# One projection block moved beside another, squares summed on VectorE, fillers laid anew

### Which function is being tuned?

```python
mod = jnp.dot(jax.nn.silu(c), w_ada[l]) + b_ada[l]
sh1, sc1, g1, sh2, sc2, g2 = jnp.split(mod[:, None, :], N_MOD, axis=-1)
h = rmsnorm(x, g_mix[l]) * (1 + sc1) + sh1
z = jnp.dot(h, w_in[l])
zq, zk, zv, zu, gq, gk, gv, gg, ga = jnp.split(z, split_idx, axis=-1)
...
x = x + g1 * jnp.dot(mix, w_out[l])
h2 = rmsnorm(x, g_ffn[l]) * (1 + sc2) + sh2
gate, up = jnp.split(jnp.dot(h2, w_gu[l]), 2, axis=-1)
x = x + g2 * jnp.dot(jax.nn.silu(gate) * up, w_down[l])
```

### What does the change do?

- `kvu0` leaves the start of the second stage. Its panels stand right behind those of `wide0`, two of each in each of three groups of 16 modulation panels, and the last two of each at the end of the first stage. Its own tile sums in bank 7, its second in the free columns of the bank of `wide0`'s sample tile. `wide0` is taken out of the banks once `kvu0` is done.
- The first stage has nine modulation blocks instead of ten; the blocks shared with VectorE move by one.
- The first eight modulation blocks alternate between banks 5 and 6, and are turned in the bank in which they were summed.
- VectorE adds up the squares of x, and TensorE sums over partitions once instead of 16 times. The norm comes at panel 6 instead of 8.
- Fillers: the work of the small steps counts half, and six modulation panels stand ahead of the output projection instead of two.
- VectorE and ScalarE take a panel's small steps first, then the split of the panel five ahead (before: the split of the one four ahead first); VectorE's modulation share comes last.

```diff
-ADA_SHARED = ADA[10:18]
+ADA_SHARED = ADA[9:17]
+N_H = 8
...
-        if group >= 0 and at in WIDE_AFTER:
-            out.append(("wide0", 4 // PK * group + WIDE_AFTER.index(at)))
+        if 0 <= group < 3 and at in FIRST_AFTER:
+            out += [(b, 4 // PK * group + FIRST_AFTER.index(at)) for b in FIRST]
+    out += [(b, i) for i in (6, 7) for b in FIRST]
...
-    work = [(x, 0) for x in whole("kvu0", "kvu1", *WIDE[1:])]
+    work = [(x, 0) for x in whole("kvu1", *WIDE[1:])]
...
-    work += [(x, steps[n + 1]) for n, x in enumerate(OWN[:N_IN])]
+    work += [(x, steps[n + 1] // 2) for n, x in enumerate(OWN[:N_IN])]
...
-N_FIRST, WIDE_AFTER = 10, (9, 13)
-BEFORE_OUT, COVER = 2, 8
+FIRST = ("wide0", "kvu0")
+N_FIRST, FIRST_AFTER = 9, (9, 13)
+BEFORE_OUT, COVER = 6, 8
...
+OWN_BANK = ("kvu0", 0)
+WITH_SAMPLE = ("kvu0", 1)
+RING = [x for x in ACC if x != OWN_BANK]
...
-RAW, HIS, AHEAD = 9, 6, 4
+RAW, HIS, AHEAD = 9, 6, 5
...
-        _at = max(_at, (_n - 2, 1) if _n <= LAST["wide0"] else (_n - AHEAD, 0))
+        _at = max(_at, (_n - 2, 1) if _n <= LAST["kvu0"] else (_n - AHEAD, 1))
...
+        if use == OWN_BANK:
+            return PB[:, 7, :]
+        return PB[:, RING_AT[use] % N_ACC, 196 if use == WITH_SAMPLE else 0:NB]
+
+    def ada_bank(x):
+        return PB[:, 5 + (x % 2 if x < N_H else 0), :]
...
-    NORM_AT = KT // 2
+    SUM_AT, NORM_AT = 5, 6
...
-            panel_done(a, n)
+            panel_done(a, LAST["kvu0"] if b == "wide0" else n)
...
+        for k in range(1, KT):
+            if k > 1:
+                d.wait_ge(S["ss_add"], k - 1)
+            d.wait_ge(S["square_a"], (k + 1) // 2)
+            d.wait_ge(S["square_g"], k // 2 + 1)
+            first = SA[:, 0:PRIOR] if k > 1 else SQ[0][:, :]
+            d.tensor_tensor(SA[:, 0:PRIOR], first, SQ[k % 4][:, :], ALU.add).then_inc(S["ss_add"], 1)
...
-            if n + AHEAD in DVE_PANELS:
-                ada_part(n + AHEAD)
             if n == NORM_AT:
...
             for x in SPLIT_AT.get((n, 1), ()):
                 lo(x)
+            if n + AHEAD in DVE_PANELS:
+                ada_part(n + AHEAD)
...
-            if i == first and x:
+            if i == first and 2 <= x <= N_H:
+                e.wait_ge(*side_sem(f"turn{x - 2}"))
+            elif i == first and x > N_H:
                 e.wait_ge(S["ada_rows"], x)
...
-            e.matmul(acc_bank(("ss", 0))[:, 0:PRIOR], cst("ones"), SQ[k % 4][:, :], start=(k == 0), stop=(k == KT - 1))
...
+            e.matmul(acc_bank(("ss", 0))[:, 0:PRIOR], cst("ones"), SA[:, 0:PRIOR], start=True, stop=True)
...
-            if n < NORM_AT:
-                sum_x(2 * n)
-                sum_x(2 * n + 1)
+            if n == SUM_AT:
+                sum_x()
```

More of the change, by code:

```diff
@@ L196, with acc_earlier @@
 ACC_AT = {x: n for n, x in enumerate(ACC)}
+OWN_BANK = ("kvu0", 0)
+WITH_SAMPLE = ("kvu0", 1)
+RING = [x for x in ACC if x != OWN_BANK]
+RING_AT = {x: n for n, x in enumerate(RING)}
+def acc_earlier(use):
+    n = RING_AT.get(use, 0) - N_ACC
+    return None if n < 0 or use == WITH_SAMPLE else RING[n]
 def acc_engine(use):
@@ L219 @@
 for _k, _b in enumerate(WIDE):
-    beside(LAST[_b] + (1 if _k < 3 else 0), f"fold{_k}")
+    beside(LAST[_b] + (4, 1, 1, 0)[_k], f"fold{_k}")
 for _k, _steps in STEPS.items():
@@ L234 @@
 SIDE_N = {s: n for n, s in enumerate(SIDE)}
+H_TURNS = [f"turn{x}" for x in range(N_H)]
+SIDE_RING = [s for s in SIDE if s not in H_TURNS]
 def side_engine(step):
@@ L358, in program @@
     SQO = sb("SQO", [P, KT, OWN_N])
+    SA = sb("SA", [P, PRIOR + OWN_N])
     RS = sb("RS", [P, PRIOR + OWN_N])
@@ L425, in program @@
         "const_in c_in b_g1_in b_g2_in gate_w_in late_in xtok_in gfin_in cs_zero c_silu ones_made ada_sum hs_zero h_sample fold_made ga_ones used sampled w_hi w_lo w_lo_pool "
-        "square_a square_g square_own ss_mm rstd1 xn mod_added mod_done h_scaled aff_own aff1 h_hi h_lo ada_rows "
+        "square_a square_g square_own ss_add ss_own ss_mm rstd1 xn mod_added mod_done h_scaled aff_own aff1 h_hi h_lo ada_rows "
         "acc_act acc_dve side_mm side_act side_dve "
@@ L444, in acc_bank @@
     def acc_bank(use):
-        return PB[:, ACC_AT[use] % N_ACC, :]
-    ADA_BANK = 5
+        if use == OWN_BANK:
[3 more added lines that the diff above has]
+        return PB[:, 5 + (x % 2 if x < N_H else 0), :]
     def side_bank(step):
-        return PB[:, 6 + SIDE_N[step] % 2, :]
+        if step in H_TURNS:
+            return ada_bank(H_TURNS.index(step))
+        return PB[:, 6 + SIDE_RING.index(step) % 2, :]
     def low(n):
@@ L536, in _ @@
             if k >= 4:
-                g.wait_ge(S["ss_mm"], k - 3)
+                g.wait_ge(S["ss_add"], max(k - 4, 1))
             g.tensor_tensor(SQ[k % 4][:, :], XP[:, k, 0:PRIOR], XP[:, k, 0:PRIOR], ALU.mult).then_inc(S["square_g"], 1)
-        g.wait_ge(S["ss_mm"], KT)
+        g.wait_ge(S["ss_add"], KT - 1)
         g.memset(GA[:, :], 1.0).then_inc(S["ga_ones"], 1)
@@ L665, in rows @@
                 side_done(a, side_of_ada(x - 1))
-            copy(RWS[:, :], PB[:, ADA_BANK, :], "ada_rows")
+            copy(RWS[:, :], ada_bank(x), "ada_rows")
         def squares():
@@ L674, in squares @@
                 if k >= 4:
-                    a.wait_ge(S["ss_mm"], k - 3)
+                    a.wait_ge(S["ss_add"], max(k - 4, 1))
                 copy(SQ[k % 4][:, :], XP[:, k, 0:PRIOR], "square_a", ACT.Square)
         def rms1():
-            a.wait_ge(S["ss_mm"], KT)
+            a.wait_ge(S["ss_mm"], 1)
             for t, c in enumerate((slice(0, PRIOR), slice(PRIOR, PRIOR + OWN_N))):
@@ L1181, in _ @@
         side.update({f"at{f}": lambda f=f: act_lo(f) for f in range(N_GU)})
+        for k in range(1, KT):
[5 more added lines that the diff above has]
+            d.tensor_tensor(SA[:, 0:PRIOR], first, SQ[k % 4][:, :], ALU.add).then_inc(S["ss_add"], 1)
+            if k == 1:
+                d.wait_ge(S["square_own"], 1)
+                d.tensor_reduce(SA[:, PRIOR:PRIOR + OWN_N], SQO[:, :, :].rearrange("p k t -> p t k"), AX_X, ALU.add)\
+                    .then_inc(S["ss_own"], 1)
         d.wait_ge(S["const_in"], 16)
@@ L1249, in ada_panel @@
                 at = n_of(b, i - 1 + j // PK) % RAW
-                mm = e.matmul(PB[32 * j:32 * j + 32, ADA_BANK, :], CS[:, PK * (i - 1) + j, :],
+                mm = e.matmul(ada_bank(x)[32 * j:32 * j + 32, :], CS[:, PK * (i - 1) + j, :],
                               RW[at][:, NB * (j % PK):NB * (j % PK) + NB], start=(i == first + 1),
@@ L1259, in ada_panel @@
                     c = slice(NB // 2 * (j // 2), NB // 2 * (j // 2) + NB // 2)
-                    mm = e.matmul(PB[32 * j:32 * j + 32, ADA_BANK, c], ON[:, j % 2, :],
+                    mm = e.matmul(ada_bank(x)[32 * j:32 * j + 32, c], ON[:, j % 2, :],
                                   AD[ADA_SHARED.index(b) % 2][:, j % 2, c], start=False, stop=True, skip_group_check=True)
@@ L1288, in sample @@
                 mm = e.matmul(acc_bank((b, SAMPLE))[32 * j:32 * j + 32, 0:half], HS[:, PK * i + k, :],
-                              RW[n % RAW][:, c:c + half], start=(i == 0), stop=(i == panels_of(b) - 1))
+                              RW[n % RAW][:, c:c + half], start=(i == 0), stop=(i == panels_of(b) - 1),
+                              skip_group_check=True)
             mm.then_inc(S["sampled"], 1)
@@ L1308, in w_panel @@
             for t in tiles_of(b):
[L1309 to L1312, removed]
+                if i == 0 and acc_earlier((b, t)):
+                    e.wait_ge(*acc_sem(*acc_earlier((b, t))))
                 if b in WIDE and t == SAMPLE:
@@ L1322, in w_panel, with sum_x @@
                     c = slice(width * j, width * j + width_t)
-                    first, last = k == 0, k == total - 1
+                    first, last = k == 0 and (b, t) != WITH_SAMPLE, k == total - 1
                     wh, wl = WH[SPLIT[n] % HIS][:, c], low(n)[:, c]
-                    e.matmul(out, h[:, k, cols], wh, start=first, stop=False)
-                    e.matmul(out, l[:, k, cols], wh, start=False, stop=False)
-                    mm = e.matmul(out, h[:, k, cols], wl, start=False, stop=last)
+                    e.matmul(out, h[:, k, cols], wh, start=first, stop=False, skip_group_check=True)
+                    e.matmul(out, l[:, k, cols], wh, start=False, stop=False, skip_group_check=True)
+                    mm = e.matmul(out, h[:, k, cols], wl, start=False, stop=last, skip_group_check=True)
             mm.then_inc(S["used"], 1)
[L1330 to L1334, removed]
-            e.matmul(acc_bank(("ss", 0))[:, 0:PRIOR], cst("ones"), SQ[k % 4][:, :], start=(k == 0), stop=(k == KT - 1))
-            mm = e.matmul(acc_bank(("ss", 1))[:, 0:OWN_N], cst("ones"), SQO[:, k, :], start=(k == 0),
-                          stop=(k == KT - 1))
-            mm.then_inc(S["ss_mm"], 1)
+        def sum_x():
+            e.wait_ge(S["ss_add"], KT - 1)
+            e.wait_ge(S["ss_own"], 1)
```

(18 more changed lines are left out.)

### What does the profiler show before the change?

How to read it: one execution, slowest core, us unless ns; L and a number is a source line. 1 busy time by engine, 2 the same in 40 slices (tenths; PEclk the granted TensorE clock), 3 DMA queues, 4 the chain that set the end, 5 groups by cost and what they waited for, 6 DMA issues and landing times.

```text
span 995.4 us, 11632 instructions; the slowest of 8 cores (983.9 to 995.4 us)
## 1 busy us (share of the span) xinstructions
PE 872.0 (88%) x4403; PEld 513.4 (52%) x4403; DVE 628.0 (63%) x738; ACT 486.1 (49%) x593; POOL 52.9 (5%) x55
## 2 busy tenths in 40 slices
PE   1966788999999888988969899999999999989985
PEld 0422455888888633434435454545555545545553
DVE  0144324676756674243569787878888888878785
ACT  1212113512221374235266476767666776766664
POOL 1200000000000202000015200000000000000000
PEclk9978887999999987997979999999999999999998
DMA  8899999987898895897799999999999999999994
GB/s 274 285 311 327 311 310 316 289 296 277 282 296 286 270 308 153 262 346 268 254 327 330 323 340 323 343 328 341 332 332 332 328 338 326 341 321 343 320 334 152
DMA packets 86450, 302.96 MB, mean 304 GB/s; under 512 B 9922, under 2 KB 12255, under 8 KB 86190
## 3 DMA queue, kind: packets, MB, share of 16 engines
q1 hardware_dynamic: 84650, 297.41, 90.2%
q0 software_dynamic: 1456, 4.57, 2.0%
q10 hardware_dynamic: 288, 0.23, 0.1%
HBM read 300.31 MB, written 1.93 MB: 304 GB/s over the span
## 4 chain that ended last, share of the span: by engine, by line
PE 56%; DMA 26%; DVE 7%; ACT 6%; issue 3%; POOL 1%; SPq 1%; ACTq 0%; DVEq 0%
DMA RW<-in_weights 26%; PE PB L1325 15%; PE PB L1326 13%; PE PB L1327 13%; PE PB L1250 5%; ACT WH L617 3%; DVE WL L890 2%; PE PB L1335 2%; PE PB L1288 1%; DVE AD L911 1%; PE PB L1524 1%; PE PB L1377 1%; PE PB L1385 1%; PE PB L1371 1%; DVE WX L890 1%
## 5 line engine op out<-in xcount | busy, mean ns | idle before, releaser
L617 ACT ACTIVATE WH<-RW 128x1024 fp32r<-128x1024 f32 (+2 forms) x376 | 384.9, 1031 | 280.9 <-DMA RW<-in_weights 276.4
L890 DVE TENSOR_TENSOR WL<-RW,WH 128x1024 fp32r<-128x1024 f32 (+1 forms) x338 | 414.2, 1237 | 145.7 <-ACT WH L617 141.8
L1325 PE MATMUL PB<-WH,H2H 128*68 128x512 f32 x352 | 143.1, 407 | 11.1 <-DVE WL L890 10.2
L1326 PE MATMUL PB<-WH,H2L 128*68 128x512 f32 x352 | 138.9, 395 | 0.0
L1327 PE MATMUL PB<-WL,H2H 128*68 128x512 f32 x352 | 138.9, 395 | 0.0
L1250 PE MATMUL PB<-RW,CS 128*32 128x512 f32 x640 | 94.3, 673 | 18.2 <-DMA RW<-in_weights 18.2
L1325 PE MATMUL PB<-WH,HH 128*128 128x388 f32 (+1 forms) x272 | 96.9, 356 | 0.0
L1326 PE MATMUL PB<-WH,HL 128*128 128x388 f32 (+1 forms) x272 | 94.2, 346 | 0.0
L1327 PE MATMUL PB<-WX,HH 128*128 128x388 f32 x256 | 88.8, 347 | 0.0
L1325 PEld LDWEIGHTS PB<-WH,H2H 128*68 128x68 f32 x352 | 48.6, 138 | 69.6 <-DVE WL L890 42.8
L1325 PE MATMUL PB<-WH,AH 128*68 128x512 f32 x176 | 71.5, 406 | 9.3 <-DVE WL L890 9.1
(11 more groups left out here) (239 smaller groups left out, 823.7 us busy)
## 6 DMA issues: line engine op xcount, KB each, us to landing
RW<-in_weights SPq DMA_DIRECT2D x520, 512.0 KB, 9.2
RW<-in_weights SPq DMA_DIRECT2D x32, 388.0 KB, 7.9
RW<-in_weights SPq DMA_DIRECT2D x16, 384.0 KB, 5.7
XP<-in_x_t SPq DMA_DIRECT2D x4, 896.0 KB, 14.0
XO<-in_x_own_t SPq DMA_DIRECT2D x1, 664.0 KB, 6.2
G<-in_b_g SPq DMA_DIRECT2D x1, 512.0 KB
SS<-in_gla_state POOLq DMA_DIRECT2D x1, 512.0 KB, 12.3
G<-in_b_g POOLq DMA_DIRECT2D x1, 512.0 KB, 8.3
```

What stands on the lines that cost most here:

```text
L617: a.activation(WH[s % HIS][:, 0:w], RW[n % RAW][:, 0:w], ACT.Copy).then_inc(S["w_hi"], 1)
L890: d.tensor_tensor(low(n)[:, 0:w], RW[n % RAW][:, 0:w], WH[s % HIS][:, 0:w].bitcast(F32), ALU.subtract)\
L1325: e.matmul(out, h[:, k, cols], wh, start=first, stop=False)
L1326: e.matmul(out, l[:, k, cols], wh, start=False, stop=False)
```

### How long did it take before?

| stretch, us | TensorE busy | VectorE busy | granted clock | DMA share | GB/s |
|---|---|---|---|---|---|
| 50 to 75 | 15.80 of 25 | 12.12 | 0.73 | 1.00 | 310 |
| 75 to 100 | 16.90 of 25 | 11.17 | 0.84 | 1.01 | 327 |
| 150 to 175 | 22.12 of 25 | 10.11 | 0.80 | 0.99 | 314 |
| 200 to 225 | 24.19 of 25 | 18.16 | 1.00 | 0.84 | 301 |
| 250 to 300 | 48.61 of 50 | 32.16 | 1.00 | 0.89 | 291 |
| 400 to 450 | 44.64 of 50 | 14.91 | 1.00 | 0.90 | 303 |
| 450 to 500 | 41.78 of 50 | 20.92 | 0.90 | 0.77 | 260 |
| 600 to 700 | 96.06 of 100 | 80.25 | 1.00 | 1.00 | 333 |

### What happened to the run time?

The edit hardly moved the run time (+0.35%).

The changed kernel took 1004.33 us against 1000.64 us for the kernel before (medians of 20 runs each). The ratio is 1.0035, 95% interval 1.0018 to 1.0051: slower by a third of a per cent, and outside the forecast range of 970 to 999 us. A few runs of each kernel were disturbed and lie far above the median; the ratio leaves them out.

What follows compares the result with a forecast made beforehand. Weight stream bounds before about 175 us and behind 500 us, TensorE between, with neither sole limit among small steps. -25 + 8 - 3 - 3 = -23 us, less 7 us not arriving: -16 us, at 984 us, range 970 to 999 us.

Steps and rivals of the forecast that it cites:

- 30 us for kvu0: Stretch bound by TensorE: kvu0's 96 products, 48 at 342 ns and 48 at 286 ns, leave it, 16.4 + 13.7 us.
- the prediction's 5 us for the modulation block: One modulation block moves into the stretch bound by TensorE: four pairs of panels at 0.99 us plus its turn, about 5 us.
- the bound stretch: The part where TensorE sets the pace, after about 175 us and before 500 us; predicted to lose about 25 us of TensorE.
- the fillers "as nought": The new fillers, along with the earlier steps, were counted as changing the time by nothing.
- TensorE idles 7 us of a group: Early stretch: 7 us idle in a 29.4 us group of 16 modulation panels, against 7.5 us for two kvu0 panels.
- 1 MB less: Early stretch, where the stream of weights sets the pace: it carries 1 MB less, -3 us.
- The tail, +8 us: Last four panels of wide0 and kvu0 come together without modulation behind; early stretch can't absorb everything free: 8 us charged.
- The squares, -3 us: Squares leave TensorE, 16 turns of 0.97 us; only what held the stream counts, 0.12 of 25 us: -3 us.
- The strongest way to be slower: Splits behind steps make TensorE wait for VectorE's low parts; joined wide0 and kvu0 hold buffers: 1008 us. Slower overall: 0.09.
- The other half of that way: The joined wide0 and kvu0 hold the ring of buffers, part of the way to end at 1008 us.
- a discount for what doesn't arrive: Stretch of small steps, where neither engine is the sole limit: 7 us of the 25 us gain taken off.

### Why was the prediction wrong?

**What set the outcome.** The kernel came out 3.5 us slower because the new fillers put 72 modulation panels instead of 52 among `wide1` to `wide3`, right behind the place that `kvu0`'s work had left. The stretch turned from TensorE's into the stream's: on the same core TensorE was busy 147.8 of 160 us from 185 to 345 us instead of 153.7, and the stream's share rose from 0.90 to 0.98. Behind it the fillers were missing and TensorE had to make up its work: from 385 to 465 us it was busy 73.6 of 80 us instead of 67.9, and the stream's share fell from 0.90 to 0.82. With the old filler rule put back alone the kernel took 995.3 us, a ratio to the kernel before of 0.9988 instead of 1.0035. With four of the six panels ahead of the output projection put back among the earlier blocks it went to 1011.3 us, a ratio of 1.0092. So of the two new filler rules it is counting the small steps half that costs once `kvu0` is moved, and the six panels ahead of the output projection hold it down. Nothing was there to pay for it, since the move of `kvu0` alone gave a ratio of 0.9988, with 1.0 within its interval (0.9971 to 1.0004).

**The step that failed first: 30 us for kvu0.** The prediction had the stretch bound by TensorE lose 30 us of `kvu0`'s products: their number (48 and 48) times the mean duration in the list of groups (342 and 286 ns). But these instructions overlap: in the timeline each lasts 0.34 us and the next starts 0.175 us after it, and the shorter ones start 0.12 us apart. The block takes 14 us. Take the prediction's 5 us for the modulation block that comes back from that, and the bound stretch loses 9 us of TensorE, not 25. The Trainium skill's page "Perfetto Trace Analysis", section "Identifying the Most-Contended Engine", says that matmul busy time is a poor measure of how near a kernel is to its limit, because pipelined instructions look smaller in the trace. That it misleads is so here, but the other way: a product's record is twice what the product costs. An estimate for 384 columns from the formula for a single matmul at the full clock in the Trainium skill's page "TensorE: Matmul & The Clock Gate", section "Back-to-back issue gap" (columns / 2.4 + 2.5 ns), is 162.5 ns. The trace has 175 ns between starts in a row of products.

**The step that failed second: the fillers "as nought".** The prediction counted the new fillers as nothing. They cost 4.7 us once `kvu0` was moved, and nothing that can be told from zero (ratio 0.9974 against 0.9986) with `kvu0` behind. The rule shares out the fillers by the columns of the work left. Counting the small steps half shifts panels to the front, and taking `kvu0` and its width out does the same a second time: 52 panels among the wide blocks become 58 by the move alone, 64 by the rule alone, 72 by both. That the cost needs both is only just clear of the noise (a difference of 0.0059 in the ratio, give or take an estimated 0.0057).

**"TensorE idles 7 us of a group, so the early stretch takes kvu0 up."** It took up almost nothing. Idle time from the first quarter of h to the end of `wide0` was 25.1 us before and 23.3 us after, while the stretch grew from 111.6 to 121.4 us. The room was there (two panels of `kvu0` need 3.5 us a group, not the 7.5 us of the prediction), but the stream set the pace, at a share of 0.95 to 1.00 from 50 to 150 us on the slowest core. So the panels were paid for in bytes: a group of 16 modulation panels with its share of `wide0` went from 29.5 to 32.9 us, and the last quarter of h came at 150.3 instead of 142.4 us, 7.9 us late. The prediction took 3 us off for 1 MB less in the early stretch. That holds for the whole first stage, but up to the last quarter of h the stream carries six panels of `kvu0`, 2.4 MB, more.

**The tail, +8 us.** The prediction charged 8 us because the last four panels of `wide0` and `kvu0` come together. They do, and they can only be multiplied when the last quarter of h is there: they landed at 156.7 to 160.4 us on the slowest core, TensorE was through them at 174.8 us, and the stream's share from 150 to 185 us was 0.74 instead of 0.985 (medians of eight cores), 8.6 us of stream time. So the size was about right, in part by luck, since it was set with durations of `kvu0` twice too long. Against the 9 us that the stretch bound by TensorE gains, that leaves next to nothing.

**The squares, -3 us.** About right in the trace, not confirmed by the whole time. The first quarter of h came 2.5 us earlier. With `kvu0` behind and the old fillers, so with squares on VectorE, alternating banks and the new order alone, the first copy out of the first gate block's bank came at 576.6 us instead of 579.6, but the ratio was 0.9986 with an interval of 0.9951 to 1.0021. With `kvu0` beside `wide0` and the old fillers the ratio was 0.9988 whether the squares were summed by VectorE in the new order or by TensorE in the old one. With the squares gone from it, TensorE waits for the stream there (busy 14.12 of 25 us with the stream at 1.00, from 25 to 50 us), so 15 us less work on it was worth some 3 us at most.

**The strongest way to be slower.** The prediction put it at the splits behind the small steps, and at 1008 us. With the old order put back alone the ratio was 1.0023 against 1.0035, with overlapping intervals: at most a small part. The other half of that way, that the joined `wide0` and `kvu0` hold the ring of buffers, did happen (the share of 0.74 above), but by itself the move didn't make the kernel slower.

**The sum again.** With a `kvu0` of 14 us: -9 for the bound stretch, +8 for the tail, -3 for 1 MB less, -3 for the squares is -7 us, and with a discount for what doesn't arrive about -5 us. Measured with the old fillers was -1.2 us, with -4.3 to +1.9 as its interval, so even the corrected sum is too hopeful by some 4 us. With the new ones +4.7 is added, and that is the outcome. The count of fillers by stretch would have warned of the rest.

**What stays open.** Two panels more among the wide blocks and two more up to `gg0`, four fewer at the end, cost 5.7 us, more than two panels' time in the stream. Whether that is the grouping (fours instead of twos) or VectorE's share in them wasn't separated. Nor was the 8 us that the stage up to `gq` takes longer with the same six fillers. In it, on core 2, TensorE waited 3.75 us for a panel to land and then 3.43 us for VectorE's part of a split, and ran at a granted clock of 0.50 from 370 to 380 us.

### What carries over to other kernels?

Cost a group of overlapping matmuls by the distance between their starts in the timeline, never by the mean duration; a factor of two is easily hidden. In a kernel that mixes work bound by an engine with panels bound by the stream, write down for each stretch how many panels of either kind it gets before and after, since taking work out of a stretch and adding fillers to it push the same way, and together they cost 4.7 us here where either alone cost nothing that could be measured. Work with panels of its own that is put into a stretch bound by the stream lengthens it by their bytes, whatever idle time the engine shows there, and the part of it that depends on the last input of the stage queues at the stage's end.

### What did the runs show of the hardware?

- After a wait TensorE ran at half its rate for a while. In the changed kernel the products of 388 columns behind the wait that ended at 158.55 us on core 6 start 0.32 to 0.33 us apart, and those from 133.11 us on 0.175 us apart; the granted clock is 0.50 from 158 to 162 us, after TensorE had been busy 3.5 of the 8 us before, and 0.86 from 150 to 175 us. These are its two levels, 1.2 and 2.4 GHz. So a stretch with idle time offers less room than the idle time says.
- On core 2 of the changed kernel the stream at a share of 0.98 moved 300 GB/s from 185 to 345 us, and at 1.00 it moved 329 GB/s from 600 to 700 us. A fourth of the panels of the first stretch are narrower (388 columns for each 128 rows instead of 512); whether that is the cause wasn't tried.
